# Prompt rows of the expert sum: columns 512 to 1023 move from TensorE to VectorE

## The chip, the cores and the metric

One core of a Trainium2 chip runs the whole program in one launch. The metric is the device time of one execution in microseconds. A measurement is the median of a few runs, and beside it stands one execution taken by the hardware profiler, in which every instruction and transfer has a record.

## What is computed

The reference is one step of a two-layer backbone on five blocks of 128 tokens: block 0 is the prompt, blocks 1 to 4 are the sample. In each layer a block is normed, projected, mixed by three kinds of heads (neighbourhood attention, pooling, latent attention), projected back and added. Then comes the expert retrieval, which is what this case is about:

```python
q = (xb @ wq).reshape(n, PEER_HEADS, 2, half)
s = jnp.einsum('nhpk,pmk->nhpm', q, sub_keys)
...                                    # two top-16 and a top-16 of their sums: e (indices), g (softmax)
act = jax.nn.gelu(jnp.einsum('nd,nhkd->nhk', xb, u[e]))
return jnp.einsum('nhk,nhkd->nd', (g * act), v[e])
```

For each token, each of 8 heads picks 16 of 16384 experts. With 1024 columns per row, every token needs 128 rows of `u` (dot products) and 128 rows of `v` (a weighted sum). All is float32.

## The kernel before

**Rows and steps.** What the program calls a row is one (block, head, k): for each of the 128 tokens, one expert row of 1024 columns, gathered to the token's partition, 512 KB in all. There are 1280 rows: 128 for each of the ten (layer, block) pairs, numbered 0 to 9. Rows 0 to 127 are the prompt in layer 0 and rows 640 to 767 the prompt in layer 1 (`BLOCK_ROWS` is 128, `NB` is 5). Sixteen rows, one head of a block, are a unit.

**The order.** All engines follow one list of steps, `whole_order`. Its backbone is the step ("row", r). `weave` puts pieces of the other work, the mixer (modulation, norms, projections, attention), after each row step by estimated costs. Each engine walks the list in order and does its part of each step, so the order on every queue is fixed when the program is built. During steps 0 to 91 the list weaves in the projections of the sample in layer 0 and its first attention block, during 92 to 217 the middle blocks; in layer 1, steps 664 to 733 and 734 to 857 have the same for the last two blocks and the first one.

**What row step r does.** There are two rings of four buffers in SBUF, one for `u` rows and one for `v` rows.
- GpSimd (`expert_row`, L1061): gathers v row r - 16 with an indirect DMA as soon as row r - 20, the last user of its buffer, is summed (`v_done`), then u row r + 4 as soon as the dot product of row r is done. It waits in that order.
- VectorE (L1791): the dot product of row r with the tokens (which stand in PSUM), then a piece of the top-k of a later unit. After sixteen rows ScalarE makes the gelu and VectorE the sixteen weights.
- ScalarE (L1337): a 128x128 diagonal matrix with the weights of row r - 18; seven such matrices are in a ring (`DIAGS`).
- TensorE (L2126): adds row r - 20 (`V_LAG`) to the block's sum: diagonal times row, in two halves of 512 columns, each into its own bank of the PSUM tile `acc` (`expert_sum` in the profile). In float32 each half is two matmul instructions, so a row has four.

When the last row of a block is summed, ScalarE copies `acc` to SBUF (`sum_copied`), TensorE starts the next block only after that, and two steps later VectorE gates the sum and adds it to the tokens (`finish`). Before a unit's indices are written over those of four units ago, VectorE waits for the rows of the old one (`all_v_done`). The last 20 rows of all are shared already: every second one is added by VectorE (`add_row`, L1774) in full width to an SBUF tile.

Of the kernel before, what the change touches and what calls it, by code (L numbers as in the profile page):

```python
# [7 lines left out]
D = 1024  # L8
KC = D // P
LAYERS = 2  # L10
NB = 5
# [47 lines left out]
def added_by_dve(row):  # L59
    return row % 2 == 1 and any(a <= row < e for a, e in SHARED_ROWS)  # L60

# [401 lines left out]
def build(nc, x_prompt, x_sample, c, c_ctx, cache_nat_k, cache_nat_v, cache_mla_ckv, cache_mla_krope,  # L463
# [6 lines left out]
    with ExitStack() as ctx:  # L470
# [285 lines left out]
        added = Steps(sem("v_rows_added"), [r for r in range(ALL_ROWS) if added_by_dve(r)])  # L756
        idx_ready, gelu_ready, weights_ready = sem("experts_ready"), sem("gelu_ready"), sem("expert_weights_ready")
# [57 lines left out]
        def v_done(row):  # L815

            return added.done(row) if added_by_dve(row) else summed.done(row)

        def all_v_done(row):

            last_pe = max(r for r in pe_rows if r <= row)
            theirs = [r for r in added.no if r <= row]
            return [summed.done(last_pe)] + ([added.done(theirs[-1])] if theirs else [])
# [149 lines left out]
        def _(pool):  # L973
# [87 lines left out]
            def expert_row(r):  # L1061
                if r == 0:
                    for row in range(U_RING):
                        row_u(row)
                v = r - V_LAG + V_RING
                if 0 <= v < ALL_ROWS:
                    i, no = v_place[v]
                    if no:
                        pool.wait_ge(*v_done(v_turns[i][no - 1]))
                    elif i >= V_RING:  # L1070
                        pool.wait_ge(u_done, ALL_ROWS - U_RING + i - V_RING + 1)
                    gather(peer_v, v_buffer(v), v_fills(v), v)
                if r + U_RING < ALL_ROWS:
                    row_u(r + U_RING)
# [9 lines left out]
        def _(sc):  # L1084
# [252 lines left out]
            def expert_row(r):  # L1337
# [10 lines left out]
                if past >= 0 and past % BLOCK_ROWS == BLOCK_ROWS - 1:  # L1348
# [5 lines left out]
                    sc.wait_ge(*summed.done(past))  # L1354
# [13 lines left out]
        def _(dve):  # L1368
# [421 lines left out]

            def expert_row(r):  # L1791
# [20 lines left out]
                if past >= 0 and added_by_dve(past):  # L1812
                    add_row(past)
                n = past // BLOCK_ROWS
# [15 lines left out]
        def _(pe):  # L1830
# [295 lines left out]
            def expert_row(r):  # L2126
# [7 lines left out]
                if 0 <= row < ALL_ROWS and not added_by_dve(row):  # L2134
# [6 lines left out]
                    for hf in range(2):  # L2141
                        ins = t_.matmul(acc[:, hf * 512:(hf + 1) * 512], diags[:, at * P:(at + 1) * P],  # L2142
                                        v_buffer(row)[:, hf * 512:(hf + 1) * 512],
                                        start=first == 0, stop=row == last_of_pe[n])
# [93 lines left out]
```

## Time and profile before

| what | us |
|---|---|
| median of 3 runs | 4170.15 |
| lowest and highest | 4163.17, 4172.04 |
| the profiled execution's own time | 4171.2 |
| its span, first to last instruction | 4169.4 |
| mean granted TensorE clock | 0.971 of full speed |

The engines run side by side, so busy times don't add up to the span. A group line of the profile names the line of the program, the engine and operation, what is written and read, the shape and how often; behind the bar stand the time in which one such instruction ran, the mean of one in ns, and the idle time of the engine just before them with what ended it. The clock is a mean of two levels, 1.00 (2.4 GHz) and 0.50 (1.2 GHz). Matmuls are pipelined, so one takes longer from start to end than the next one is behind it.

### The profile page before, as it was taken

How to read it: one execution, taken by the hardware profiler on the slowest of the kernel's cores; microseconds unless marked ns; L12 is line 12 of the kernel's file. 1: busy time of each engine (PE TensorE's matmuls, PEld its weight loads, DVE VectorE, ACT ScalarE, POOL GpSimd, SP SyncE). 2: the span in 40 equal slices, each digit the busy share in tenths (PEclk: the TensorE clock that was granted, in tenths of full speed). 3: DMA queues.
4: the chain of work that ended last, by engine and by line, in shares of the span. 5: the costliest groups of instructions: out<-in, count | busy, mean ns of one | idle time of the engine just before them, and what ended most of it. 6: DMA issues, size and time to landing. Idle time of an engine off the chain costs nothing.

```text
span 4169.4 us, 37745 instructions
## 1 busy us (share of the span) xinstructions
PE 3501.0 (84%) x10578; PEld 1674.9 (40%) x10578; DVE 2559.4 (61%) x6439; ACT 960.6 (23%) x2479; POOL 2577.7 (62%) x2836
## 2 busy tenths in 40 slices
PE   6789889989887778878887889998898887777776
PEld 3445445544334233434342445554443432222222
DVE  1366547767655556566666656677676666666664
ACT  1222213322211112122222222222232222122221
POOL 1067446666665556676667654566666677777776
PEclk8799999999999899999999999999999999999999
DMA  7587899999999999999999979999999999999999
GB/s 254 188 285 274 305 353 395 375 390 405 358 370 374 404 403 361 348 346 381 396 398 409 372 283 335 342 388 402 399 393 366 364 403 409 405 406 405 404 401 355
DMA packets 472837, 1522.03 MB, mean 365 GB/s; under 512 B 60053, under 2 KB 78777, under 8 KB 472121
## 3 DMA queue, kind: packets, MB, share of 16 engines
q0 software_dynamic: 368640, 1342.34, 83.3%
q1 hardware_dynamic: 103992, 177.28, 11.9%
q8 instruction: 90, 1.47, 0.1%
q14 instruction: 115, 0.93, 0.1%
HBM read 1513.77 MB, written 5.67 MB: 364 GB/s over the span
## 4 chain that ended last, share of the span: by engine, by line
PE 37%; DMA 30%; POOL 16%; issue 9%; DVE 5%; ACT 1%; SPq 1%; DVEq 0%; POOLq 0%; ACTq 0%
DMA expert_rows<-in_peer_v,experts 24%; PE expert_sum L2142 20%; POOL expert_rows L1050 14%; DMA expert_rows<-in_peer_u,experts 5%; PE work L1901 4%; PE work L2093 3%; PE work L2108 2%; PE work L2037 2%; PE work L2064 2%; PE work L1844 2%; DVE expert_rows L1804 2%; POOL stat_rstd L1000 1%; DMA weight_ring<-in_w_mod 1%; PE work L1993 1%; PE work L1873 1%
## 5 line engine op out<-in xcount | busy, mean ns | idle before, releaser
L2142 PE MATMUL expert_sum<-expert_rows,weight_diagonals 128*128 128x512 f32 x5080 | 2471.0, 616 | 484.9 <-DMA expert_rows<-in_peer_v,experts 448.7
L1804 DVE CUSTOM_DVE_ANT_0 expert_rows<-expert_rows,tokens 128x1024 f32<-128x1024 f32 x1280 | 1556.9, 1216 | 866.7 <-DMA expert_rows<-in_peer_u,experts 860.9
L1050 POOL DMA_INDIRECT expert_rows<-in_peer_v,experts x1280 | 1228.4, 960 | 876.5 <-PE expert_sum L2142 666.8
L2142 PEld LDWEIGHTS expert_sum<-expert_rows,weight_diagonals 128*128 128x128 f32 x5080 | 901.4, 193 | 1713.8 <-issue 1387.3
L1050 POOL DMA_INDIRECT expert_rows<-in_peer_u,experts x1280 | 1214.5, 949 | 452.9 <-issue 346.2
L1334 ACT ACTIVATE weight_diagonals<-ident,expert_weights 128x128 f32<-128x128 f32 x1270 | 446.6, 392 | 558.5 <-PE expert_sum L2142 331.7
L1901 PE MATMUL work<-weight_ring,h_or_mixed 128*128 128x384 f32 (+3 forms) x800 | 252.2, 470 | 4.3 <-DMA weight_ring<-in_w_in 4.3
L1844 PE MATMUL work<-ident,scratch 128*128 128x128 f32 (+1 forms) x782 | 132.7, 293 | 95.1 <-DVE scratch L1434 38.0
L1901 PEld LDWEIGHTS work<-weight_ring,h_or_mixed 128*128 128x128 f32 x800 | 146.7, 194 | 110.4 <-issue 55.6
L1844 PEld LDWEIGHTS work<-ident,scratch 128*128 128x128 f32 (+1 forms) x782 | 101.2, 147 | 190.7 <-issue 73.9
L1273 ACT ACTIVATE scratch<-work,neg_max 128x640 f32<-128x640 f32 (+3 forms) x120 | 77.3, 645 | 403.9 <-DVE neg_max L1595 403.6
L2108 PEld LDWEIGHTS work<-h_or_mixed,weight_ring 128*128 128x128 f32 x1024 | 143.5, 195 | 36.2 <-issue 30.2
L2108 PE MATMUL work<-h_or_mixed,weight_ring 128*128 128x128 f32 (+1 forms) x1024 | 152.6, 304 | 2.7 <-ACT h_or_mixed L1148 1.9
L997 POOL TENSOR_SCALAR stat_biased<-stat_sums 128x6 f32<-128x6 f32 (+1 forms) x82 | 17.1, 208 | 222.3 <-DVE stat_sums L1455 83.1
L2093 PE MATMUL work<-weight_ring,scratch 128*128 128x512 f32 x320 | 140.7, 592 | 0.0
L1595 DVE TENSOR_REDUCE neg_max<-work 128x1 f32<-128x640 f32 (+3 forms) x120 | 76.3, 636 | 104.3 <-PE work L2037 102.5
L1323 ACT ACTIVATE gelu_dots<-dots 128x16 f32<-128x16 f32 x80 | 17.3, 216 | 466.0 <-DVE dots L1804 465.6
L1804 DVE DVE_READ_ACCUMULATOR2_ANT dots<- 128x1 f32 x1280 | 104.9, 82 | 0.0
L1323 ACT ACT_TABLE_LOAD x78 | 100.1, 1283 | 1.4
L1634 DVE COPY scratch<-work 128x512 f32<-128x512 f32 x20 | 13.8, 691 | 138.6 <-PE work L2093 138.6
L1455 DVE TENSOR_REDUCE stat_sums<-scratch 128x6 f32<-128x576 f32 (+1 forms) x42 | 27.5, 656 | 105.6 <-ACT scratch L1166 62.2
L2093 PEld LDWEIGHTS work<-weight_ring,scratch 128*128 128x128 f32 x320 | 60.7, 190 | 76.9 <-issue 76.9
(180 smaller groups left out, 2513.2 us busy)
## 6 DMA issues: line engine op xcount, KB each, us to landing
weight_ring<-in_w_mod SPq DMA_DIRECT2D x24, 2048.0 KB, 17.8
weight_ring<-in_w_out SPq DMA_DIRECT2D x16, 2048.0 KB, 18.9
weight_ring<-in_peer_wq SPq DMA_DIRECT2D x16, 2048.0 KB, 10.1
expert_rows<-in_peer_u,experts POOLq DMA_INDIRECT x1280, 7.4
expert_rows<-in_peer_v,experts POOLq DMA_INDIRECT x1280, 7.3
weight_ring<-in_w_in SPq DMA_DIRECT2D x12, 1536.0 KB, 12.9
weight_ring<-in_w_in SPq DMA_DIRECT2D x4, 2048.0 KB, 10.7
weight_ring<-in_t_pool SPq DMA_DIRECT2D x4, 2048.0 KB, 10.6
```

The source lines that it names most:

```text
L1050: g.indirect_dma_start(buffer, None, table, bass.IndirectOffsetOnAxis(ap=idx_st[:, col:col + 1], axis=0),).then_inc(row_in, 16)
L1273: a_.activation(prob[i % 2][:, 0:n], src[:, 0:n], ACT.Exp, bias=nmax[:, i % 2:i % 2 + 1], accum_out=rsum[:, at:at + 1]).then_inc(banks.fre ...
L1323: a_.activation(gel[:, e * TOPK:(e + 1) * TOPK], dots[:, e * TOPK:(e + 1) * TOPK], ACT.Gelu_apprx_tanh).then_inc(gelu_ready, 1)
L1334: a_.activation(diags[:, at * P:(at + 1) * P], ident[:, :], ACT.Copy, scale=wgt[:, col:col + 1]).then_inc(diag_ready, 1)
L1804: v_.tensor_tensor_reduce(out=u_ring[r % U_RING], in0=u_ring[r % U_RING], in1=tokens[:, :], scale=1.0, scalar=0.0, op0=ALU.mult, op1=ALU.a ...
L1844: ins = t_.transpose(dst[0:n, j * P:(j + 1) * P], v, ident[:, :])
L1901: ins = t_.matmul(dst[:, lo:n], hT(b, kk), wt[:, kk, lo:n], start=kk == 0, stop=kk == KC - 1)
L2037: ins = t_.matmul(dst[:, col:col + m * P], lhs, tile(first, m)[lo:lo + n, :, pick, :], start=True, stop=True)
L2064: ins = t_.matmul(dst[:, h * DH:(h + 1) * DH], prob_T[item_no[item] % 2][:, k, :], val, start=k == 0, stop=k == len(blocks) - 1)
L2093: ins = t_.matmul(dst, o_T[:, kk, :], wt[:, kk, :], start=kk == 0, stop=kk == KC - 1)
L2108: ins = t_.matmul(dst[:, 0:len(blocks) * P], wt[:, kk, (h % 4) * P:(h % 4 + 1) * P], h_blocks[:, blocks[0]:blocks[-1] + 1, kk, :], start=k ...
L2142: ins = t_.matmul(acc[:, hf * 512:(hf + 1) * 512], diags[:, at * P:(at + 1) * P], v_buffer(row)[:, hf * 512:(hf + 1) * 512], start=first = ...
```

## The change

For rows 0 to 127 and 640 to 767, TensorE sums only columns 0 to 511. VectorE multiplies columns 512 to 1023 of the row by the weight and adds them to the other bank of `acc`, in place, in the row step in which TensorE does its half (20 after the dot product), behind its dot product and its piece of top-k. A buffer of the v ring comes free, and a block's sum is complete, when both have done their part.

```diff
+HALVED_BLOCKS = (0, NB)
+
+
+def halved(row):
+    return row // BLOCK_ROWS in HALVED_BLOCKS
...
+        halves = Steps(sem("v_halves_added"), [r for r in range(ALL_ROWS) if halved(r)])
...
-            return added.done(row) if added_by_dve(row) else summed.done(row)
+            parts = [added.done(row) if added_by_dve(row) else summed.done(row)]
+            return parts + ([halves.done(row)] if halved(row) else [])
...
-            return [summed.done(last_pe)] + ([added.done(theirs[-1])] if theirs else [])
+            half = [r for r in halves.no if r <= row]
+            return ([summed.done(last_pe)] + ([added.done(theirs[-1])] if theirs else [])
+                    + ([halves.done(half[-1])] if half else []))
...
-                        pool.wait_ge(*v_done(v_turns[i][no - 1]))
+                        for last in v_done(v_turns[i][no - 1]):
+                            pool.wait_ge(*last)
...
-                    sc.wait_ge(*summed.done(past))
+                    for last in v_done(past):
+                        sc.wait_ge(*last)
...
+            def add_half(row):
+
+                unit, k = divmod(row, TOPK)
+                n, first = divmod(row, BLOCK_ROWS)
+                weight = wgt[:, unit % 2 * TOPK + k:unit % 2 * TOPK + k + 1]
+                if first == 0 and n:
+                    dve.wait_ge(sum_copied, n)
+                dve.wait_ge(weights_ready, unit + 1)
+                dve.wait_ge(*v_landed(row))
+                if first == 0:
+                    v_.tensor_scalar(acc[:, 512:D], v_buffer(row)[:, 512:D], weight, None,
+                                     ALU.mult).then_inc(halves.sem, 1)
+                    return
+                dve.wait_ge(*halves.done(row - 1))
+                v_.scalar_tensor_tensor(out=acc[:, 512:D], in0=v_buffer(row)[:, 512:D], scalar=weight,
+                                        in1=acc[:, 512:D], op0=ALU.mult, op1=ALU.add).then_inc(halves.sem, 1)
...
+                if past >= 0 and halved(past):
+                    add_half(past)
...
-                    for hf in range(2):
+                    for hf in range(1 if halved(row) else 2):
```

## Rows read from the trace of the kernel before

**Rows 1.** The page: busy time, share of the span and instructions.

```profile
PE 3501.0 (84%) x10578; PEld 1674.9 (40%) x10578; DVE 2559.4 (61%) x6439; ACT 960.6 (23%) x2479; POOL 2577.7 (62%) x2836
```

**Rows 2.** Busy time of each engine in windows of the span.

```profile
core 0: us, PE busy (x) PEld busy (x) DVE busy (x) ACT busy (x) POOL busy (x), PEclk, DMA share, GB/s
...
249.10:310.00 60.90, 55.38 (x153) 27.18 (x152) 33.09 (x88) 14.51 (x39) 41.08 (x51) 1.00 0.81 277
310.00:378.20 68.20, 61.32 (x225) 35.30 (x223) 41.45 (x109) 20.19 (x58) 50.08 (x78) 1.00 0.80 277
378.20:449.70 71.50, 61.60 (x180) 30.41 (x181) 36.96 (x96) 15.54 (x41) 41.66 (x54) 0.93 0.81 282
449.70:522.20 72.50, 65.01 (x295) 40.34 (x293) 45.73 (x109) 23.43 (x62) 28.52 (x31) 1.00 0.90 307
522.20:596.20 74.00, 67.37 (x265) 37.63 (x263) 33.39 (x85) 14.60 (x39) 35.02 (x38) 0.95 0.90 334
596.20:649.80 53.60, 42.19 (x142) 20.40 (x142) 34.02 (x81) 13.17 (x34) 29.35 (x31) 0.97 1.03 405
649.80:691.60 41.80, 41.80 (x169) 24.16 (x168) 34.32 (x83) 13.51 (x36) 30.87 (x33) 1.00 1.02 403
691.60:749.10 57.50, 55.16 (x213) 30.82 (x212) 43.32 (x109) 17.85 (x44) 38.85 (x42) 1.00 0.99 380
...
2314.50:2357.80 43.30, 37.36 (x122) 16.93 (x121) 28.46 (x67) 12.04 (x29) 24.65 (x29) 0.92 1.01 387
2357.80:2424.00 66.20, 64.56 (x189) 33.73 (x188) 33.68 (x88) 14.78 (x39) 39.49 (x50) 1.00 0.81 283
2424.00:2496.80 72.80, 61.02 (x202) 33.78 (x202) 40.20 (x101) 16.40 (x45) 44.71 (x62) 0.95 0.86 319
2496.80:2568.10 71.30, 70.81 (x303) 41.61 (x302) 46.28 (x111) 23.70 (x62) 32.02 (x34) 1.00 0.93 322
2568.10:2640.40 72.30, 65.92 (x268) 39.47 (x267) 34.00 (x87) 14.83 (x40) 32.17 (x36) 0.95 0.90 326
2640.40:2685.10 44.70, 42.25 (x154) 22.97 (x153) 33.93 (x83) 14.90 (x39) 31.22 (x33) 1.00 1.03 408
2685.10:2735.70 50.60, 47.00 (x168) 26.43 (x168) 34.19 (x84) 13.41 (x36) 30.32 (x32) 0.90 0.88 336
2735.70:2791.50 55.80, 53.64 (x202) 29.58 (x201) 43.04 (x108) 17.78 (x44) 38.80 (x41) 1.00 1.00 389
3467.60:3634.00 166.40, 128.79 (x271) 46.05 (x270) 112.70 (x287) 35.28 (x85) 120.83 (x129) 1.00 1.02 407
```

**Rows 3.** The chain of waits from 249 to 450 us (start, us, what).

```profile
276.51 6.87 PE work L1901 x16
283.38 3.43 PE expert_sum L2142 x8
```

**Rows 4.** GpSimd's waits, 249.1 to 596.2 us (us in total, times, longest).

```profile
POOL expert_rows L1050 <- PE expert_sum L2142: 89.7, 36, 6.9
```

**Rows 5.** Groups by line and shape on VectorE.

```profile
L1768 DVE TENSOR_TENSOR block_sum<-block_sum,work 128x512 f32<-128x512 f32 x20 | 13.5, 685 | 6.0 <-PE work L2082 5.2
...
L1788 DVE SCALAR_TENSOR_TENSOR block_sum<-expert_rows,expert_weights,block_sum 128x1024 f32<-128x1024 f32 x9 | 11.6, 1284 | 17.0 <-DMA expert_rows<-in_peer_v,experts 17.0
...
L1772 DVE TENSOR_TENSOR h_or_mixed<-mla_qkv_or_x_and_queries,block_sum 128x1024 f32<-128x1024 f32 x3 | 3.7, 1227 | 0.3
```

**Rows 6.** The timeline of GpSimd, one gather of many alike.

```profile
671.65 0.95 POOL L1050 DMA_INDIRECT expert_rows<-in_peer_u,experts  x1 [0.30 <-issue]
```

**Rows 7.** Gathers of 596.2 to 749.1 us, then of 3467.6 to 3634 us.

```profile
DMA to landing us min/median/max: 4.9/6.8/14.7
...
DMA to landing us min/median/max: 7.1/7.9/9.2
```

**Rows 8.** A window with little mixer work.

```profile
1372.80:1483.50 110.70, 82.06 (x229) 30.86 (x228) 56.25 (x147) 18.08 (x46) 60.65 (x65) 0.88 1.03 404
```

**Rows 9.** The page: the group of the expert sum's matmuls.

```profile
L2142 PE MATMUL expert_sum<-expert_rows,weight_diagonals 128*128 128x512 f32 x5080 | 2471.0, 616 | 484.9 <-DMA expert_rows<-in_peer_v,experts 448.7 <-ACT weight_diagonals L1334 26.3 <-ACT block_sum L1355 7.2
```

## The prediction

> **What bounds the kernel now.** I read the page first. Over the whole span TensorE is busy 84% and VectorE 61% [rows 1], but that is a mean over unlike stages, so I cut the span into windows and read each window's loads. The change touches two stretches only: v rows 0 to 127 and 640 to 767. A v row is summed 20 row steps after its dot product (V_LAG), so the stretches are steps 20 to 147 and 660 to 787. The windows in [rows 2] start at the dot product of every sixteenth step: 249.10 us is step 16 (of its 16 steps 12 carry a sum) and 2357.80 is step 672. Three have another length: 2314.50 starts at step 660 (12 steps), and 691.60 to 749.10 and 2735.70 to 2791.50 hold the 20 steps from 128 and from 768. The last line of the group is 64 steps with no mixer work beside them.
>
> The reader is to see two kinds of window. *Heavy* ones (249.10 to 596.20, and 2357.80 to 2640.40: 347.1 and 282.6 us) take 61 to 74 us. TensorE is busy 84 to 99% there, VectorE 45 to 65%, and the DMA moves 277 to 334 GB/s, where 407 is reached in the window with expert rows alone. The chain of waits runs through projections and row sums on TensorE [rows 3], and GpSimd, which issues the gathers, stands 89.7 us in the first heavy stretch until TensorE has released a v buffer [rows 4]. So TensorE bounds them. In *light* windows (596.20 to 749.10, 2314.50 to 2357.80, 2640.40 to 2791.50) a step takes 2.6 to 3.6 us; TensorE is busy 79 to 100%, but six of the seven also move 380 to 408 GB/s: the DMA is full beside it, and a shorter TensorE row can give next to nothing.
>
> **What is removed.** One of two column halves per row: two of four matmuls. In the chain eight such matmuls (two rows) take 3.43 us [rows 3], 0.43 us each, so a row loses 0.86 us of TensorE: 13.8 us per 16 rows, 10.3 per 12, 17.2 per 20, 220 us for the 256 rows. The weight loads of the removed matmuls go with them.
>
> **What is added.** One VectorE multiply-add of 128x512 per row, 256 in all (two of them plain multiplies), in one operand and out in PSUM. The trace has no such form. The full-width one in SBUF takes 1284 ns, a tensor_tensor 1227 at 1024 columns and 685 (a mean of ops reading PSUM) at 512 [rows 5]; so 1284 - (1227 - 685) = 742 ns alone. Instructions on VectorE overlap by some hundredths, so I take 0.72 us of busy time: 11.5 us per 16 rows, 8.6 per 12, 14.4 per 20. Bounds: 0.69 and 1.28 us (no gain from half the columns); 0.72 is nearest to the 512-column row.
>
> **What is moved.** (a) The add stands in step r for row r - 20. Its v row was gathered just before the u row that the dot product of step r has waited for already, so its landing wait is met; its weight and its predecessor are older work of VectorE itself. Queued behind the add are VectorE's mixer operations of that step and the next dot product; ScalarE, GpSimd and TensorE wait for those. (b) GpSimd's v gather now waits for both engines. Before, VectorE's part of step r was over with the dot product; now it ends with the top-k piece and the add. The u gather of row r + 4 is queued behind it, so a ring loop forms: three VectorE steps must cover two gather issues and one landing. Issues stand 1.25 us apart, 0.94 and 0.30 of idle time [rows 6]; the landing is 6.8 us in the light windows of block 0 (median, 14.7 at most) and 7.9 where the DMA is full [rows 7]. I read this as (2.5 + 6.3)/3 = 2.9 us a row, 6.3 being a little under the median as fewer bytes will be in flight; that is no more than VectorE needs by itself, and it falls inside the factor below. (c) VectorE waits for the copy of the old sum before row 640 (behind it stand a dot product and the block's closing step), and ScalarE's two copies wait for the last half row too, with TensorE's next block behind them. TensorE stood 7.2 us in all for nine such copies [rows 9]; I take 1.5 us for the three waits, between 0 and 6.
>
> **The sum.** For each window: the largest of four loads, times a factor for what the engines lose to each other. Loads after the change: TensorE's busy time less 0.86 a row; VectorE's plus 0.72 a row; GpSimd's busy time plus the 0.30 us before each of some 32 gathers (9.6 us); the DMA's bytes at 407 GB/s. Before, heavy windows took 1.01 to 1.19 times their TensorE load, 1.10 as the middle one (74.00/67.37); light ones 1.00 to 1.08 times their largest load, 1.04 in the middle (57.50/55.16). The same factors are used after.
> - Block 0, heavy: 50.7 (GpSimd: 41.1 + 9.6), 59.7 (GpSimd: 50.1 + 9.6), 51.3 (GpSimd), 57.2 (VectorE: 45.7 + 11.5), 60.7 (DMA: 74.0 x 334/407). Sum 279.6, times 1.10 = 307.6, against 347.1: **39.5 us off**.
> - Block 5, heavy: 50.8 (TensorE: 64.6 - 13.8), 57.1 (DMA), 57.8 (VectorE), 57.9 (DMA). Sum 223.6, times 1.10 = 246.0, against 282.6: **36.6 us off**.
> - Light, full DMA: 596.20 and 2314.50 stay as they are (DMA loads 53.3 of 53.6 and 41.2 of 43.3).
> - Light, VectorE now largest: 34.3 + 11.5 = 45.8; 43.3 + 14.4 = 57.7; 33.9 + 11.5 = 45.4; 34.2 + 11.5 = 45.7; 43.0 + 14.4 = 57.4. Sum 252.0, times 1.04 = 262.1, against 250.4 now: **11.7 us on**.
>
> So VectorE hides the 0.72 us only where TensorE's mixer work stood in its way; where the mixer is thin it becomes the bound. With (c): 4171.2 - 39.5 - 36.6 + 11.7 + 1.5 = 4108.3. The base is the profiled execution's own time (span 4169.4), 1 us over the median of the runs, 4170.15, so I forecast **4108 us**. Everything after step 787 keeps its length, since those steps are paced by the DMA and by their own mixer work.
>
> Its own spread: with factors 1.01 and 1.00 the loads give 629.7 - 503.2 = 126.5 off in the heavy windows and 1.6 on in the light ones: 4046. With 1.19 and 1.08, and 6 us for (c): 629.7 - 598.8 = 30.9 off, 272.2 - 250.4 = 21.8 on: 4168.
>
> **Rivals.**
> 1. *The ring loop decides (slower).* Place: the light windows, through GpSimd's queue. If landings stay at 7.9 us, a row takes (2.5 + 7.9)/3 = 3.47 us: 55.5 us for 16 rows, 69.3 for 20; against 53.6, 41.8, 57.5, 44.7, 50.6 and 55.8 now that is 56.6 on. In the heavy windows VectorE is then the pacer too, and each row gains only 0.86 - 0.72 = 0.14, 20 us over the 140 rows there: 4171 + 57 - 20 = **4208**. It decides from the point at which three VectorE steps are shorter than two issues and a landing. For: landings of up to 14.7 us. Against: in the light windows the gathers are issued 1.25 us apart for long runs, and the latency seen is mostly the queue that these make.
> 2. *The latency chain of the mixer takes the gain (about the same).* Projection, squares, sums, rstd, scaling, turn go round four engines, and VectorE is in it twice. If the added 0.72 lies on that chain in every step, the heavy windows gain 20 us and the light ones lose 12: 4171 - 20 + 12 = **4163**. For: the chain holds VectorE and GpSimd pieces too. Against: VectorE stands idle 25 to 41 us in each heavy window, mostly until TensorE or what follows directly from it is done.
> 3. *The add is not half a row.* At 1.28 us, VectorE loads become 62.0, 57.5, 66.2 and 54.2, 60.7, 66.8 in heavy windows, 54.5, 54.8, 68.9, 43.9, 54.4, 54.7, 68.6 in light ones; by the same factors that is 39 off and 69 on, with (c): **4202**. This would also be the case where the change doesn't do what it says. Against: 685 against 1227 ns for half the columns.
> 4. *TensorE's clock falls.* In the light windows TensorE's busy share would drop from 0.79 and more to about 0.6. The window with expert rows alone has a granted clock of 1.00, full 2.4 GHz, at a busy share of 0.77 [rows 2]; 1372.80 to 1483.50 has 0.88 at 0.74, that is, part of it at 1.2 GHz [rows 8]. At half clock throughout, TensorE's remaining work in the seven light windows doubles to 57, 56, 76, 54, 57, 66 and 73 us, 80 us more than forecast for them; if half of that comes, **4148**. The Trainium skill (TensorE: Matmul & The Clock Gate, Part 1: The HAM clock gate) says that the throttled state is the default and activity releases it, which speaks for this rival; the trace agrees in that the half-speed stretches are few where TensorE is busiest.
>
> **How the numbers follow.** Forecast 0.68; rival 1: 0.12; 2: 0.07; 3: 0.04; 4: 0.09. A measurement here tells a change from none at about 0.2%, 8 us. Faster: the forecast and rival 4, 0.77. Same: rival 2, 0.07. Slower: rivals 1 and 3, 0.16. The range takes in the forecast's own spread (4046 to 4168) and a part of the slower cases: 4045 to 4180.
>
> **What would show it.** Right: half the matmuls on the expert sum for these rows; 256 new VectorE instructions of 0.69 to 0.78 us; heavy windows 7 to 14 us shorter each (except one or two), light ones 0 to 6 us longer; GpSimd's wait for TensorE in them mostly gone and a wait for VectorE in its place; the second, untouched stretches as before. Wrong: light rows above 3.3 us with VectorE idle until a u row lands (rival 1); heavy windows unchanged with VectorE's idle time moved, not shrunk (2); adds above 1 us (3); a granted clock below 0.8 in the light windows and TensorE late (4).

## The result and the profile after

The changed kernel takes 4187.17 us (median of ten runs, 4180.07 to 4199.96), the kernel before 4170.42 us beside it: a ratio of 1.0047 with an interval of 1.0033 to 1.0061. It is slower by 17 us in the medians and by 20 us by the ratio. Forecast were 4108 us, 62 us the other way, and the range of 4045 to 4180 misses the time too. The profiled execution of after took 4182.16 us (span 4180.4), 11 us more than that of before.

The page of after, its engine shares and the two groups of the expert sum (columns as in [rows 1] and [rows 9]):

```profile
PE 3353.8 (80%) x10066; PEld 1603.0 (38%) x10066; DVE 2720.2 (65%) x6695; ACT 959.2 (23%) x2479; POOL 2577.6 (62%) x2836
...
L2174 PE MATMUL expert_sum<-expert_rows,weight_diagonals 128*128 128x512 f32 x4568 | 2272.1, 623 | 555.8 <-DMA expert_rows<-in_peer_v,experts 510.8
...
L1818 DVE SCALAR_TENSOR_TENSOR expert_sum<-expert_rows,expert_weights,expert_sum 128x512 f32<-128x512 f32 x254 | 189.5, 746 | 0.0
```

The change does what it says. The expert sum has 512 matmuls fewer (4568 for 5080), VectorE 256 instructions more, 254 of them multiply-adds of 746 ns in the mean. TensorE is busy 147 us less, VectorE 161 us more. Neither moves the time by anything near that.

The windows of after begin at the same steps as those of [rows 2], so line stands against line: first steps 16 to 147, then 660 to 787.

```profile
248.90:311.30 62.40, 50.64 (x129) 24.95 (x127) 40.86 (x99) 14.66 (x39) 38.67 (x49) 0.89 0.75 257
311.30:385.90 74.60, 55.73 (x191) 34.30 (x191) 52.24 (x124) 20.21 (x57) 53.59 (x81) 0.84 0.80 277
385.90:458.10 72.20, 57.09 (x157) 27.85 (x158) 47.53 (x112) 15.60 (x40) 39.79 (x52) 0.83 0.78 265
458.10:526.00 67.90, 56.48 (x264) 36.41 (x263) 55.85 (x127) 25.23 (x65) 30.62 (x33) 0.95 0.93 330
526.00:596.50 70.50, 51.74 (x224) 29.63 (x222) 43.77 (x101) 12.81 (x35) 30.82 (x35) 0.88 0.96 357
596.50:650.70 54.20, 36.56 (x119) 17.06 (x118) 44.17 (x99) 12.95 (x34) 31.24 (x33) 0.84 1.02 388
650.70:697.40 46.70, 32.38 (x129) 18.36 (x128) 44.07 (x100) 13.20 (x36) 30.73 (x32) 0.96 0.96 357
697.40:755.80 58.40, 41.90 (x170) 24.81 (x168) 55.63 (x129) 17.30 (x44) 37.92 (x41) 0.94 0.97 366
...
2319.10:2365.30 46.20, 32.02 (x104) 14.23 (x103) 35.91 (x78) 12.00 (x29) 25.29 (x29) 0.82 0.99 366
2365.30:2434.40 69.10, 57.36 (x174) 30.67 (x172) 43.95 (x103) 15.39 (x41) 40.09 (x50) 0.95 0.77 276
2434.40:2507.20 72.80, 51.65 (x153) 27.86 (x154) 49.60 (x117) 16.38 (x44) 43.86 (x61) 0.81 0.87 316
2507.20:2576.60 69.40, 60.93 (x275) 37.53 (x274) 56.23 (x128) 24.57 (x64) 32.66 (x35) 0.95 0.96 336
2576.60:2641.30 64.70, 52.17 (x231) 32.92 (x229) 44.38 (x101) 13.75 (x37) 30.50 (x34) 0.89 0.93 337
2641.30:2690.90 49.60, 34.12 (x117) 18.72 (x116) 43.80 (x98) 14.18 (x39) 29.78 (x32) 0.86 1.00 385
2690.90:2740.10 49.20, 33.76 (x137) 20.06 (x137) 44.48 (x100) 13.30 (x36) 31.10 (x33) 0.93 0.94 343
2740.10:2799.50 59.40, 42.58 (x159) 24.73 (x158) 55.51 (x128) 17.21 (x44) 38.32 (x41) 0.91 0.98 363
```

The reader is to see this. In the heavy windows of block 0 (the first five, together 347.6 us; 347.1 before) TensorE is busy 50 to 57 us of 62 to 75, VectorE 41 to 56, GpSimd 31 to 54: after the change no engine is near full in any of them (the DMA is, in the last two: 0.93, 0.96), and together they are as long as before. In block 5 they give 6.6 us (276.0 for 282.6). The first three windows of block 0 are longer than before by 1.5, 6.4 and 0.7 us, the last two shorter by 4.6 and 3.5. The light windows take 363.7 us, 347.3 before: 16.4 on. Everything else is unchanged (2944.2 against 2943.3 us from step 148 to 659 and from 788 on). One profile differs from another even in windows that a kernel leaves alone: steps 96 to 147 took 152.9 us before and 152.5, 151.8 and 148.5 us in three kernels further down that change nothing there (e7, e12, e13). So a difference of 3 to 5 us in a single window proves little, unless several kernels show it.

GpSimd's waits (columns as in [rows 4]) and the longest of TensorE's, both of after, 248.9 to 596.5 us:

```profile
POOL expert_rows L1061 <- DVE expert_sum L1818: 59.6, 27, 7.5
POOL expert_rows L1061 <- PE expert_sum L2174: 37.6, 14, 8.3
...
PE work L1876 <- DVE scratch L1529: 14.7, 5, 3.9
PE expert_sum L2174 <- DMA expert_rows<-in_peer_v,experts: 9.9, 6, 3.4
PE work L1876 <- ACT scratch L1285: 9.4, 6, 2.5
PE work L1876 <- DVE scratch L1447: 9.1, 1, 9.1
PE work L1876 <- DVE scratch L1491: 8.8, 1, 8.8
```

GpSimd stood 89.7 us until TensorE had released a v buffer [rows 4]; it now stands 97.2, of which 59.6 until VectorE's add has. And TensorE stands for the transposes of the mixer (L1876), that is, for what VectorE and ScalarE make of the projections: 48.6 us in all its waits at that line, 29.2 in the same steps before.

One of these waits, the last line, in the timeline of after (start, duration, engine, line; in brackets the idle time before and what ended it):

```profile
423.40 1.05 POOL L1061 DMA_INDIRECT expert_rows<-in_peer_v,experts  x1 [1.02 <-DVE expert_sum L1818]
424.75 0.94 POOL L1061 DMA_INDIRECT expert_rows<-in_peer_u,experts  x1 [0.31 <-DVE expert_sum L1818]
...
430.42 0.75 DVE L1468 TENSOR_REDUCE stat_sums<-scratch 128x6 f32<-128x576 f32 x1 [0.81 <-ACT scratch L1256]
...
432.21 0.94 POOL L1061 DMA_INDIRECT expert_rows<-in_peer_u,experts  x1 [0.31 <-issue]
433.22 0.20 POOL L1008 TENSOR_SCALAR stat_biased<-stat_sums 128x6 f32<-128x6 f32 x1
433.51 1.35 POOL L1011 TENSOR_TENSOR stat_rstd<-stat_biased,minus_half 128x6 f32<-128x6 f32 x1
...
434.96 0.76 DVE L1483 TENSOR_TENSOR scratch<-scratch,stat_rstd 128x576 f32<-128x576 f32 x1 [3.78 <-POOL stat_rstd L1011]
435.75 0.76 DVE L1491 TENSOR_TENSOR scratch<-scratch,gains 128x576 f32<-128x576 f32 x1
436.56 1.51 PE L1876 MATMUL work<-ident,scratch 128*96 128x128 f32 x6 [8.84 <-DVE scratch L1491]
```

VectorE has the sums at 431.2 us. GpSimd takes up its reciprocal root of them at 433.2, because the last two of eight gathers, issued one behind the other from 423.4 on, stand ahead of it in GpSimd's queue. VectorE idles 3.8 us: 2.0 for those gathers, the rest for GpSimd's own two operations. TensorE idles 8.8 us for the whole round. No engine is full here; the mixer's result goes through four queues in order.

The change didn't make this wait. The same place before (columns as above, VectorE and then TensorE):

```profile
424.25 0.76 DVE L1470 TENSOR_TENSOR scratch<-scratch,stat_rstd 128x576 f32<-128x576 f32 x1 [5.04 <-POOL stat_rstd L1000]
...
425.85 1.52 PE L1844 MATMUL work<-ident,scratch 128*96 128x128 f32 x6 [7.25 <-DVE scratch L1478]
```

VectorE stood 5.0 us and TensorE 7.2 us there already. The timeline shows what sort of chain gives these steps their length, before as after; what the change adds to it has to come from the experiments.

### The profile page after: what moved, and what is told of

It reads as the page before. It is cut to its first block, busy times and chain, and to the rows that moved or that the text cites. A ratio compares the mean times of both kernels' runs of the same rounds, so it can differ in the third digit from the quotient of the medians.

```text
span 4180.4 us, 37556 instructions
## 1 busy us (share of the span) xinstructions
PE 3353.8 (80%) x10066; PEld 1603.0 (38%) x10066; DVE 2720.2 (65%) x6695; ACT 959.2 (23%) x2479; POOL 2577.6 (62%) x2836
## 3 DMA queue, kind: packets, MB, share of 16 engines
q8 instruction: 86, 1.41, 0.1%
## 4 chain that ended last, share of the span: by engine, by line
DMA 32%; PE 30%; POOL 15%; issue 12%; DVE 8%; ACT 1%; SPq 1%; DVEq 0%; POOLq 0%; ACTq 0%
DMA expert_rows<-in_peer_v,experts 25%; PE expert_sum L2174 15%; POOL expert_rows L1061 13%; DMA expert_rows<-in_peer_u,experts 5%; PE work L1933 3%; PE work L2125 3%; DVE expert_rows L1834 3%; PE work L2140 2%; PE work L2069 1%; PE work L1876 1%; DMA weight_ring<-in_w_mod 1%; POOL stat_rstd L1011 1%; PE work L2096 1%; DVE expert_sum L1818 1%; PE work L1905 1%
## 5 line engine op out<-in xcount | busy, mean ns | idle before, releaser
L2174 PE MATMUL expert_sum<-expert_rows,weight_diagonals 128*128 128x512 f32 x4568 | 2272.1, 623 | 555.8 <-DMA expert_rows<-in_peer_v,experts 510.8
L2174 PEld LDWEIGHTS expert_sum<-expert_rows,weight_diagonals 128*128 128x128 f32 x4568 | 806.2, 194 | 1673.3 <-issue 1322.0
L1876 PE MATMUL work<-ident,scratch 128*128 128x128 f32 (+1 forms) x782 | 143.7, 305 | 157.8 <-DVE scratch L1447 49.4
L1933 PE MATMUL work<-weight_ring,h_or_mixed 128*128 128x384 f32 (+3 forms) x800 | 260.9, 482 | 4.4 <-DMA weight_ring<-in_w_in 4.4
L1876 PEld LDWEIGHTS work<-ident,scratch 128*128 128x128 f32 (+1 forms) x782 | 105.2, 153 | 263.7 <-issue 80.0
L1933 PEld LDWEIGHTS work<-weight_ring,h_or_mixed 128*128 128x128 f32 x800 | 153.4, 203 | 117.3 <-issue 62.4
L1818 DVE SCALAR_TENSOR_TENSOR expert_sum<-expert_rows,expert_weights,expert_sum 128x512 f32<-128x512 f32 x254 | 189.5, 746 | 0.0
L2140 PEld LDWEIGHTS work<-h_or_mixed,weight_ring 128*128 128x128 f32 x1024 | 143.6, 196 | 36.3 <-issue 30.3
L1008 POOL TENSOR_SCALAR stat_biased<-stat_sums 128x6 f32<-128x6 f32 (+1 forms) x82 | 17.6, 214 | 205.5 <-DVE stat_sums L1468 71.9
L1905 PE MATMUL work<-weight_ring,silu_cond 128*2 128x512 f32 x384 | 62.7, 786 | 34.3 <-DMA weight_ring<-in_w_mod 34.3
```

Of the source, the lines that this page charges most:

```text
L1818: v_.scalar_tensor_tensor(out=acc[:, 512:D], in0=v_buffer(row)[:, 512:D], scalar=weight, in1=acc[:, 512:D], op0=ALU.mult, op1=ALU.add).the ...
L1876: ins = t_.transpose(dst[0:n, j * P:(j + 1) * P], v, ident[:, :])
L1905: ins = t_.matmul(dst[32 * q:32 * q + 2, :], cond[:, kk, :], wt[:, kk, :], start=kk < MOD_TILES, stop=kk >= KC - MOD_TILES, tile_position= ...
L1933: ins = t_.matmul(dst[:, lo:n], hT(b, kk), wt[:, kk, lo:n], start=kk == 0, stop=kk == KC - 1)
L2140: ins = t_.matmul(dst[:, 0:len(blocks) * P], wt[:, kk, (h % 4) * P:(h % 4 + 1) * P], h_blocks[:, blocks[0]:blocks[-1] + 1, kk, :], start=k ...
```

## The experiments

"Lengths" below are those of the windows of one profiled execution: heavy (steps 16 to 95 and 672 to 735), light (96 to 147, 660 to 671, 736 to 787), as above. Ratios are to the kernel before, run beside it; where a cost in us is given "by the ratios", it is the ratio less one, times 4172 us. The medians of before lay between 4173.27 and 4175.97 us.

**The two halves of the change, each alone.** e1_no_add:

```diff
-                if past >= 0 and halved(past):
-                    add_half(past)
...
-                    for hf in range(1 if halved(row) else 2):
+                    for hf in range(1 if halved(row) and first else 2):
```

(and no engine waits for the adds.)

> Left out: VectorE's adds of columns 512 to 1023 (and what waits for them); TensorE sums that half only for the first row of each of the two blocks, so these columns of the sum lack 127 rows each. It is the change's saving alone. Theory A (VectorE's added work lies on the path: it delays the mixer pieces behind it and the release of the v buffers): the saving comes through, 60 to 120 us below the kernel before, about 4080, heavy windows 7 to 15 us shorter each. Theory B (TensorE's clock falls when its queue has holes, and takes the saving back): the clock of the first heavy stretch is at or below the 0.88 of the changed kernel, and the time is 4150 or more.

e2_add_only, rows 640 to 643 left out:

```diff
-                    v_.tensor_scalar(acc[:, 512:D], ...
+                    v_.tensor_scalar(block_sum[:, 512:D], ...
-                v_.scalar_tensor_tensor(out=acc[:, 512:D], ..., in1=acc[:, 512:D], ...
+                v_.scalar_tensor_tensor(out=block_sum[:, 512:D], ..., in1=block_sum[:, 512:D], ...
...
-                    for hf in range(1 if halved(row) else 2):
+                    for hf in range(2):
```

> TensorE sums both halves of every row as before; VectorE does the same 252 multiply-adds besides, into the unused SBUF tile of the block sum (rows 0 to 127 and 644 to 767), and GpSimd waits for them as in the changed kernel. It is the change's cost alone. Theory A: 60 to 120 us slower than before, 4230 to 4290. Theory B: VectorE's idle time takes most of it, and TensorE has no more holes than before: clock 0.96 or more in the heavy stretch, 4175 to 4195.

Measured: e1 4122.2 us, ratio 0.9872 (0.985 to 0.9894), between what the two theories expected; e2 4231.17 us, 1.0131 (1.0112 to 1.015). The windows of steps 32 to 63, in this order of after, e1_no_add and e2_add_only (columns as in [rows 2]; before they took 139.7 us, the sum of two lines there):

```profile
311.30:458.10 146.80, 112.82 (x348) 62.15 (x349) 99.77 (x236) 35.81 (x97) 93.38 (x132) 0.84 0.79 271
```

```profile
305.00:443.70 138.70, 105.12 (x345) 57.55 (x346) 78.23 (x204) 35.83 (x98) 93.40 (x132) 0.89 0.81 285
```

```profile
319.40:472.40 153.00, 127.49 (x405) 67.86 (x405) 100.67 (x236) 36.13 (x97) 97.95 (x131) 0.93 0.76 258
```

With half of TensorE's work on these rows gone and nothing added, the heavy windows give 39.6 us and the light ones 10.3. The 140 rows of the heavy windows lose 0.86 us each on TensorE, 120 us: a third of it arrives, 0.28 us a row. In steps 32 to 63 nothing does: 138.7 for 139.7 us, TensorE idle a quarter of the time. The adds alone put 34.4 us on the heavy windows (0.25 of each 0.745) and 21.5 on the light ones. So in the heavy windows both halves of the change come through at about a third in the mean, their sum there (39.6 off, 34.4 on) is near what after shows (6.1 off), and it is nearly nothing.

The third is a mean over two kinds of stretch. Lengths in us:

| steps | rows | before | e1_no_add | e2_add_only | after |
|---|---|---|---|---|---|
| 16 to 31 | 12 | 60.9 | 56.9 | 66.5 | 62.4 |
| 32 to 63 | 32 | 139.7 | 138.7 | 153.0 | 146.8 |
| 64 to 95 | 32 | 146.5 | 129.6 | 148.7 | 138.4 |
| 672 to 703 | 32 | 139.0 | 135.7 | 147.2 | 141.9 |
| 704 to 735 | 32 | 143.6 | 129.3 | 148.7 | 134.1 |
| light windows | 116 | 347.3 | 337.0 | 368.8 | 363.7 |

In steps 64 to 95 and 704 to 735 the saving gives 31.2 us, 0.49 of each 0.86, and the adds alone cost 7.3 us, 0.11 of each 0.745. In the 76 rows of the other heavy steps it is 8.3 us off (0.11 a row) and 27.1 us on (0.36 a row). After has both: 17.6 us off in the first kind, 11.5 on in the second. A single cell is uncertain by the 3 to 5 us named above; the sums differ by more.

By the ratios the two parts multiply to 1.0001, while after stands at 1.0047: some 19 us, with intervals that together are about 13 wide either way, are not in the two parts. The profiled executions don't show this gap: e1's (4119.8 us) is 51 below the one of before, e2's (4237.7) 66 above, 15 on in the sum, and after's is 11 on. After's ran 5 us under its median and e2's 6 above. So the windows can't place it.

**What of the adds is their time, and what the tie of the buffers.** e10_add_free is e2 with an operand that is always there; no gather waits for the add:

```diff
-                dve.wait_ge(*v_landed(row))
...
-                v_.scalar_tensor_tensor(out=block_sum[:, 512:D], in0=v_buffer(row)[:, 512:D], ...
+                v_.scalar_tensor_tensor(out=block_sum[:, 512:D], in0=mpp[:, :], ...
```

> The run with the adds alone (4231), but VectorE's operation reads a constant SBUF tile in place of the v row, so no v buffer waits for it; the same instruction, count and place, its result unused. If the tie of the v buffers to VectorE is what the adds cost, the time falls from 4231 to 4185 or less. If it is VectorE's time itself, which delays the mixer and the dot products, it stays at 4215 to 4235.

Measured: 4204.37 us, 1.0078 (1.0062 to 1.0093), between the two expectations. By the ratios the adds cost 33 us untied and 55 tied. The waits of GpSimd in e2_add_only (whole span) are those that fall away:

```profile
POOL expert_rows L1061 <- DVE block_sum L1816: 166.4, 85, 6.9
```

About half of these 166.4 us comes back as waits for TensorE's part (656.0 us in e10, 580.2 in e2). So about two fifths of what the adds cost (22 us, with some 10 either way by the intervals) comes from VectorE as a second owner of each v buffer, three fifths from its time alone, though in the heavy windows VectorE was idle 35 to 55% before. The profile of e10, whose execution was the fastest of its four (4192.6 us), puts the rest in the same places (steps 32 to 63, and 96 to 147):

```profile
312.20:459.40 147.20, 124.15 (x404) 66.45 (x404) 100.56 (x235) 36.05 (x97) 98.23 (x130) 0.95 0.77 264
...
607.90:767.70 159.80, 141.70 (x520) 76.34 (x520) 144.12 (x325) 44.53 (x114) 104.10 (x104) 0.98 0.99 379
```

147.2 for 139.7 us, without one buffer held for VectorE. TensorE has all its old work and its clock is at 0.95, so neither of the two explains the 7.5 us. In the light windows e10 has 10.1 us on where e2 has 21.5.

**What holds the steps in which e1 gains nothing.** Of the loads that the prediction had there the largest was GpSimd's. e9_norope is e1 with most of GpSimd's rotary arithmetic left out, in all layers:

```diff
-                for s in range(2):
+                for s in range(0):
...
-                pool.wait_ge(rope_step, 5 * done - 1)
-                g.tensor_tensor(v, v, cos, ALU.mult).then_inc(rope_step, 1)
-                pool.wait_ge(rope_step, 5 * done)
-                g.tensor_tensor(v, v, turned, ALU.add).then_inc(roped.sem, 1)
+                g.tensor_tensor(v, v, cos, ALU.mult).then_inc(roped.sem, 1)
```

> Left out: VectorE's adds, as in the run with the saving alone (4121; columns 512 to 1023 lack 127 rows per block), and five of the six GpSimd operations of each rotary turn (one product stays), in all blocks. If GpSimd's queue (mixer pieces and gathers in one order) is what holds steps 32 to 63, where the saving alone gave nothing (139 us), these steps shorten by 10 us or more. If the round through VectorE and ScalarE holds them, they stay within 4 us of 139.

Measured: 4107.1 us, 0.9838 (0.9822 to 0.9853); e1 had 0.9872. Steps 32 to 63:

```profile
308.00:436.50 128.50, 103.11 (x345) 56.17 (x346) 78.40 (x203) 35.75 (x98) 82.30 (x96) 0.91 0.86 306
```

GpSimd is busy 11.1 us less, the window 10.2 us shorter. Here the time of GpSimd's operations passes to the window nearly one to one once TensorE has been relieved; VectorE's and TensorE's loads are what they were in e1. VectorE's waits for GpSimd's reciprocal roots in these steps go with it: 22.2 us before, 27.6 in e1, 18.2 in e9. Two things stay together in this run: the rotary work stands ahead of the gathers and the roots in GpSimd's queue, and TensorE waits for its result as well, so it is a link of the mixer's chain itself. Which of the two gave the 10 us isn't shown. The 80 heavy steps of block 0 as a whole gain less (320.5 for 325.1 us): the windows on both sides give half of it back. Over the whole program e9 is below e1 by 14 us, with some 11 either way.

**The clock.** The granted clock over the heavy windows of block 0 fell from 0.98 to 0.88. TensorE there was busy 310.7 us before; 76 rows at 0.86 are 65 us, but it is busy only 39 us less, 271.7. So 26 us of the saving went into slower matmuls (310.7 us at a clock of 0.98, less the 65, come to 272 at 0.88). Whether time went with it is another question. e3_busy puts a matmul pair without weight (zeros, 64 partitions) beside each halved row:

```diff
...
+                    if halved(row) and first:
+                        ins = t_.matmul(acc[:, 0:512], skT[0][0:64, NKEYS:2 * NKEYS], v_buffer(row)[0:64, 0:512],
+                                        start=False, stop=row == last_of_pe[n])
```

> The changed kernel, but TensorE gets back a matmul pair of 512 columns per halved row, with weights of zero (64 of 128 partitions) added to the first half, so the sum is unchanged. TensorE has the work of before and VectorE its adds. Theory B: the clock goes back to 0.96 or more in the heavy stretch, and the time is that of the changed kernel or less (4170 to 4187). Theory A: the clock is no cause, so the pair costs on top: 4190 to 4250, as the run with the adds alone.

Measured: 4294.49 us, 1.0281 (1.0261 to 1.0301), slower than either theory expected. It doesn't answer the question. Timeline of e3_busy:

```profile
566.78 1.02 PE L2174 MATMUL expert_sum<-expert_rows,weight_diagonals 128*128 128x512 f32 x2
567.73 1.12 PE L2178 MATMUL expert_sum<-expert_rows,subkeys_t 64*128 64x512 f32 x2
568.78 1.12 PE L2174 MATMUL expert_sum<-expert_rows,weight_diagonals 128*128 128x512 f32 x2
```

The pair put in isn't equal to the removed one: from start to start the pair on 128 partitions takes 0.95 us and the one on 64 takes 1.05, 2.00 for the row, where the four matmuls of a row took 1.72 [rows 3]. And the clock of the five heavy windows of block 0 was 0.79 to 0.96, so it was not restored either. The Trainium skill (TensorEngine Tiling (Array Packing), Key Properties) says that a change of the tiling mode drains TensorE; the trace agrees in that the changing pairs cost 0.28 us a row more, though it doesn't show the drain itself.

e5_filler instead fills TensorE's idle time: one matmul of 512 columns ahead of each of its waits for the mixer, into a bank that is overwritten anyway, in steps 16 to 95 and 660 to 735. e8_noadd_filler is e1 with the same:

```diff
+            def fill(key):
+
+                if any(lo <= at_row[0] < hi for lo, hi in ((16, 96), (660, 736))):
+                    t_.matmul(empty(key)[:, 0:512], ident[:, :], mpp[:, 0:512], start=True, stop=True)
...
                 key = (ch, l, b)
+                fill((ch + "t", l, b))
...
```

> The changed kernel; ahead of each wait of TensorE for a mixer tile that it is to transpose (projections and latent heads, steps 16 to 95 and 660 to 735) stands one float32 matmul of 512 columns (0.86 us) into the bank that the transposes then overwrite, so TensorE is busy in part of its holes and nothing else changes. The clock as a cause of its own: the granted clock of steps 16 to 63 rises from 0.85 to 0.95 or more and the kernel is 10 to 30 us faster than the changed one (4187). The clock as a by-product of a chain that others set: the clock rises, but the time is the same or up to 20 us more.

> Left out: VectorE's adds (columns 512 to 1023 of both blocks lack 127 rows each), as in the run with the saving alone (4121); the same fillers as in the run beside this one. Clock as a cause: 10 to 30 us below 4121. Chain of the mixer as the limit: 4120 to 4140, steps 32 to 63 no shorter than the 139 us of before.

Measured: e5 4196.2 us, 1.0053 (1.0037 to 1.0068), after has 1.0047; e8 4123.94 us, 0.9873 (0.9858 to 0.9888), e1 has 0.9872. Steps 16 to 31 and 32 to 63 of e5_filler:

```profile
251.40:309.50 58.10, 49.59 (x135) 24.09 (x133) 40.72 (x99) 14.82 (x39) 38.77 (x49) 0.97 0.80 276
309.50:455.70 146.20, 116.64 (x378) 62.26 (x379) 99.67 (x235) 36.15 (x97) 93.33 (x132) 0.91 0.79 271
```

The clock of steps 16 to 31 went from 0.89 to 0.97 and the window from 62.4 to 58.1 us; steps 32 to 63 went from 0.84 to 0.91 and from 146.8 to 146.2 us. In e8 the clock of steps 32 to 63 went from e1's 0.89 to 0.91, and they took 140.3 us where e1 took 138.7. So 5 us at most went with the higher clock in these windows, which is no more than two profiles differ by anyway, and in the whole time nothing is left of it. The fillers cost TensorE some time themselves, so a gain of a few us may be hidden under them: a clean test of the clock was not had.

**Order.** e4_early puts the add directly behind the dot product, ahead of the top-k piece, so that the v buffer comes free earlier; e6_swap does that and issues the u gather ahead of the v gather, so that it isn't held behind the wait for the add:

```diff
+                past = r - V_LAG
+                if past >= 0 and halved(past):
+                    add_half(past)
                 for _ in range(2 if unit == 0 else 1):
                     next(ahead[0], None)
```

```diff
+                ahead = 20 <= r < 148 or 660 <= r < 788
+                if ahead:
+                    row_u(r + U_RING)
                 if 0 <= v < ALL_ROWS:
...
-                if r + U_RING < ALL_ROWS:
+                if r + U_RING < ALL_ROWS and not ahead:
```

> The changed kernel with VectorE's add directly behind the dot product of its step, ahead of the piece of top-k: the v buffer is released 0.3 to 0.7 us earlier per step, the amount of work is the same. Theory A in the form that the late release of the v buffer is what costs: 10 to 30 us faster than the changed kernel. Theory A in the form that the work itself delays the mixer, and theory B: the same within 6 us.

> The run with the early add (4179), and in the steps of the two blocks GpSimd issues the u gather ahead of the v gather, so the u row isn't held behind VectorE's add. Late release of the v buffer through GpSimd's queue as the cost: 8 to 20 us below 4179. Otherwise 4175 to 4185, or slower, as the v row now lands a gather later.

Measured: e4 4179.33 us, 1.0016 (1.0 to 1.0032); e6 4177.01 us, 0.9998 (0.9986 to 1.001). The first is under after, by 8 us in the medians and by 13 (with some 9 either way) by the ratios; the second is not told apart from the first. In e6_swap GpSimd's waits over the whole span are

```profile
POOL expert_rows L1061 <- DVE dots L1837: 248.5, 245, 9.2
...
POOL expert_rows L1061 <- DVE expert_sum L1821: 29.7, 42, 3.6
```

for 179.4 us in 100 waits for the add in after (169.1 in e4), and 91.1 us for the dot product (86.5 in e4): the wait for the add is nearly gone, the wait for the dot product stands instead, and the time is about that of e4. The tie costs, and some of it can be had back by order; it doesn't bring the gain.

**Where the trade pays.** e1 gained most in steps 64 to 95 and 704 to 735 (the table above), after lost most in the light steps. e7_select halves only the rows summed in those two stretches, 44 to 75 and 684 to 715, with e4's order. VectorE's partial sum lies in SBUF, and TensorE adds it with one matmul per block:

```diff
-HALVED_BLOCKS = (0, NB)
+HALVED_ROWS = ((44, 76), (684, 716))
...
+                    theirs = row - 4
+                    if halved(theirs) and not halved(theirs + 1):
+                        pe.wait_ge(*halves.done(theirs))
+                        t_.matmul(acc[:, 512:D], ident[:, :], block_sum[:, 512:D], start=False, stop=False)
```

e12_more adds rows 396 to 503 and 520 to 571 to it, e13_select_swap e6's order of the gathers in steps 64 to 95 and 704 to 735.

> Only rows 44 to 75 and 684 to 715 are halved (steps 64 to 95 and 704 to 735, attention and output projection); VectorE's partial sums stand in SBUF, and TensorE adds them back with one more matmul per block; the add is directly behind the dot product. By the windows of the runs so far (the early add took 11 and 6 us off these steps, the changed kernel 8 and 10) it should be 10 to 17 us faster than before: 4154 to 4162. If the gain there was only work that other windows gave up (a shift of position, not a saving), it is 4170.

> The version with selected rows (4162), with rows 396 to 503 and 520 to 571 besides (layer 0's last blocks, where layer 1's first projections are woven in and the DMA moves 350 to 400 GB/s). By the light windows of this case the VectorE adds should cost there what TensorE saves or more: 4160 to 4185. Below 4155 would mean that TensorE's share (0.8 to 0.87) decides where an add pays.

> The version with the selected rows 44 to 75 and 684 to 715 (4162), and in their steps GpSimd issues the u gather ahead of the v gather. The adds with no tie to the v buffers cost 29 us where the tied ones cost 55, so some 0.1 us per halved row is in the tie: 64 rows, up to 6 us: 4156 to 4162. If the swap gives back what it takes (the v row lands a gather later), 4162 to 4166.

Measured: e7 4162.07 us, 0.9964 (0.995 to 0.9977); e12 4182.61 us, 1.0021 (1.0011 to 1.0031); e13 4157.21 us, 0.9958 (0.9944 to 0.9972). With 64 of the 256 rows the exchange is worth 15 us, and the kernel is faster than the one before; e13 is the best measured, though its interval overlaps e7's. In e7 steps 64 to 95 take 141.4 us for 146.5, steps 704 to 735 134.9 for 143.6, and the light windows 347.2 for 347.3. e12 shows the other side, steps 416 to 523, of before and of e12_more:

```profile
1586.00:1935.60 349.60, 296.22 (x815) 144.10 (x814) 208.48 (x545) 78.10 (x211) 241.56 (x278) 0.97 0.94 350
```

```profile
1574.00:1939.80 365.80, 244.06 (x598) 120.69 (x599) 278.16 (x652) 77.35 (x206) 250.32 (x276) 0.80 0.90 334
```

TensorE is busy 52 us less where it was busy 85% of the time (108 rows at 0.86 are 93; the clock fell from 0.97 to 0.80), VectorE gets 70 us where it was busy 60%, and the stretch is 16 us longer. Steps 540 to 591, the other rows of e12, take 163.0 us for 154.5. By shares alone it looked like the stretches where the trade pays.

## Why the prediction was wrong

**The price of an add: right.** 0.72 us was taken, between 0.69 and 1.28; the median is 745 ns, in place in PSUM as in SBUF (747 in e2). Rival 3 falls with it.

**The light windows: right in the sum.** Forecast were 47.6, 60.0, 47.2, 47.5 and 59.7 us for the five in which VectorE becomes the largest load; measured 46.7, 58.4, 49.6, 49.2 and 59.4, in all 263.3 for 262.1. The two that were held unchanged because the DMA is full came out 0.6 and 2.9 us longer. Sum of the term: 16.4 for 11.7 us. The forecast had no cost for the shared buffers there; e10 against e2 (10.1 and 21.5 us on) says that they have one, so a part of the agreement may be luck.

**The three waits (c): no visible cost.** ScalarE's copies waited for VectorE's last half, but steps 128 to 147 and 768 to 787, in which they lie, are no longer than their load made them, and steps 640 to 659 keep their length (51.8 for 51.6 us). 1.5 us was within the noise.

**The heavy windows: wrong, and the whole miss.** The step that failed is "the largest of four loads, times a factor for what the engines lose to each other", with the factor 1.10 of before kept for after. It gave 553.6 us for the nine windows; they took 623.6. Held against the loads that the forecast used, the factors are now 1.23, 1.25, 1.41, 1.19 and 1.16 in block 0 and 1.36, 1.27, 1.20 and 1.12 in block 5. Two things were in that step:
- *The saving was taken as whole until the next load.* e1 shows that without any add the nine windows give 39.6 us, not the 120 of TensorE's work, nor the 76 forecast. A factor of 1.10 over TensorE's load didn't say that TensorE bounds the window. In 76 of the 140 rows only 0.11 of each 0.86 us came off. In steps 32 to 63 nothing did, where in e1 TensorE is busy 76% and the DMA at 0.81. A chain through TensorE, ScalarE, VectorE and GpSimd that was already about as long as TensorE's work fits this, and e9 and the timelines speak for it. Where most came off, in steps 64 to 95, the DMA stood at 0.97 in e1 once it had. The signs stood in [rows 2]: in the window from 310.00 the DMA at 0.80, GpSimd busy 50 of 68 us, VectorE 41, so nothing is full once TensorE is relieved. Such a stretch can have its length from a chain, and then a shorter TensorE shortens it only by what TensorE's row sums had in that chain.
- *VectorE's add was taken as free under its idle time.* e2 and e10 show that it isn't: in e2 0.25 us of each 0.745 appear. VectorE's queue is in order and the next mixer operation, or the next dot product, stands behind the add; where VectorE's idle time lies is decided by others, and a third of the add's time in the mean doesn't fall into it. About two fifths of what the adds cost in all comes from the buffers that VectorE now holds (e10).

The Trainium skill (Perfetto Trace Analysis, Identifying the Most-Contended Engine) says to optimize the engine of the highest occupancy first, though for TensorE it wants the headroom judged by the share of peak arithmetic and by the busy share of weight loads, not by the busy share of matmuls. The change and its sum went by the matmuls' busy share, 90% in the heavy windows of block 0; the weight loads were busy 49% there (170.9 of 347.1 us). The runs agree with the rule in the sign and not in the size: relieving the busiest engine by 120 us gave a third of it, with nothing put elsewhere.

**The rivals.** The second, that the mixer's latency chain takes the gain, was nearest. It foresaw 20 us off in the heavy windows, 12 on in the light ones, and 6 and 16 came. Its argument ("VectorE is in it twice", and GpSimd pieces too) was right; that GpSimd's reciprocal roots and rotary work also queue behind gathers (the timeline above) was missing in it. It had 0.07. The first, the ring loop, has its place: GpSimd's wait moved from TensorE to VectorE, and the tie costs some 22 of the 55 us that the adds cost. But the light windows were put at 55 to 69 us each by it, and they took 47 to 59; by e10 against e2 the release costs in the heavy windows (19.1 us on for 34.4) as much as in the light ones. The fourth, the clock: 0.88 for 0.98 in block 0's heavy windows, and 0.82 to 0.96 in the light ones. It fell where TensorE idled more, yet the light windows kept to VectorE's load, and e5 and e8 found no time in it beyond 5 us. That it is mostly a by-product of waiting fits this, but is not shown. The argument against the second rival, VectorE's idle 25 to 41 us, was the same mistake as in the sum: idle time that ends with TensorE's result doesn't shrink when TensorE's row sums, rather than that result, get shorter.

**A slip in the range.** The low end of the forecast's own spread, 4046, is said to be at factors of 1.01 and 1.00, but 629.7 - 503.2 has a factor of 1.00. At 1.01 it is 4051. Nothing hangs on it: the measured time lies at the other end.

**Open.** That a chain holds the heavy windows is argued from what is not full and from e9, which touches GpSimd's link in steps 32 to 63 only; how its length divides between the order on TensorE, the order on GpSimd and the operations themselves was not measured. The clock's own price is bounded only by a test in which TensorE's work changed too. And 19 us (with some 13 either way) of the difference between after and its two parts have no place, and the profiled executions don't show them.

## What to carry over

Where the busiest engine stands at 85 to 90% and no other resource is full without it, measure what its relief is worth before pricing the trade: drop the work and nothing else (e1), and add the work and nothing else (e2). If each comes through at a third in the mean, exchanging one engine's 0.86 us for another's 0.75 us is worth nothing in the mean, and in the light windows, where the receiver becomes the largest load, it costs. Then read both runs window by window, and exchange only in those in which the first run gained and the second didn't lose much (0.49 us a row against 0.11 here; e7). Put the new owner's release of a shared buffer as early in its step as it goes.

## What the runs showed of the hardware

- A multiply-add of 128x512 takes VectorE 745 ns with its sum in PSUM (after) and 747 with it in SBUF (e2): the place of the sum made no difference.
- TensorE's granted clock fell to 0.80 over 366 us with TensorE busy 67% of them (e12), where before it was 0.97 at 85%; in after's heavy windows of block 0 a slower clock ate 26 of the 65 us of matmuls taken away.
- A matmul pair on 64 partitions beside one on 128 was dearer than a second pair on 128: 2.00 us for the row against 1.72 for four matmuls on 128, though the second pair reads half the partitions (e3).
